# Scores of two units back to back in heads 0 to 5 of a differential-attention layer

**Trace summary.** The page is one execution under the profiler, slowest core; times in us unless marked ns, Lnnn a source line. Parts: engine busy times, 40 slices in busy tenths (PEclk is TensorE's granted clock), DMA queues, the critical chain, the costliest instruction groups (busy, mean ns, idle before and its releaser), DMA issues.

```text
span 2034.3 us, 37516 instructions; the slowest of 8 cores (2020.9 to 2034.3 us)
## 1 busy us (share of the span) xinstructions
PE 1838.1 (90%) x14575; PEld 1068.3 (53%) x14744; DVE 733.4 (36%) x1494; ACT 472.9 (23%) x739; POOL 228.2 (11%) x246
## 2 busy tenths in 40 slices
PE   0869889988988976799999999999999999999997
PEld 0536567666667654444455444444545454544443
DVE  2544334244344344343202332415050514233226
ACT  1534434444443444322100000000000000000022
POOL 1054212021121121000100000000000000000000
PEclk9979999999999987899999999999999999999999
DMA  9756846376484479910975473645544535446204
GB/s 198 189 107 101 99 54 81 47 77 76 49 87 60 55 93 168 193 40 1 146 82 58 67 83 51 75 65 60 84 61 64 83 43 83 55 70 83 43 1 186
DMA packets 270387, 168.78 MB, mean 83 GB/s; under 512 B 138161, under 2 KB 258993, under 8 KB 265208
## 3 DMA queue, kind: packets, MB, share of 16 engines
q0 software_dynamic: 240112, 114.06, 47.7%
q1 hardware_dynamic: 30104, 52.31, 8.1%
HBM read 258.94 MB, written 21.45 MB: 138 GB/s over the span
## 4 chain that ended last, share of the span: by engine, by line
PE 79%; DVE 7%; DMA 6%; issue 4%; ACT 2%; POOL 1%; DVEq 0%; SPq 0%; ACTq 0%; POOLq 0%
PE score L911 17%; PE score L914 17%; PE bank L946 16%; PE bank L645 6%; PE score L865 3%; PE bank L865 3%; PE bank L620 3%; DMA vc<-cv 2%; PE bank L790 2%; DMA wkv<-w_in 2%; PE bank L630 2%; PE bank L668 1%; PE score L745 1%; DMA xs<-xin 1%; POOL ut L1625 1%
## 5 line engine op out<-in xcount | busy, mean ns | idle before, releaser
L911 PE MATMUL score<-abT,wgu 128*128 128x512 bf16 (+1 forms) x2078 | 361.0, 325 | 5.0 <-issue 1.9
L914 PE MATMUL score<-abT,wgu 128*128 128x512 bf16 (+1 forms) x2069 | 362.3, 325 | 2.3
L946 PE MATMUL bank<-wd,actT 128*128 128x512 bf16 x1551 | 341.7, 379 | 6.9 <-issue 3.3
L1505 DVE TENSOR_TENSOR actT<-score,sgt 128x512 bf16<-128x512 f32 x132 | 73.7, 558 | 615.2 <-ACT sgt L1143 615.2
L1529 DVE TENSOR_TENSOR hres<-bank,hres 128x512 f32<-128x512 f32 x360 | 247.9, 691 | 85.1 <-PE bank L946 84.9
L1143 ACT ACTIVATE sgt<-score 128x512 f32<-128x512 f32 x132 | 64.8, 491 | 904.6 <-PE score L914 904.6
L911 PEld LDWEIGHTS score<-abT,wgu 128*128 128x128 bf16 x2112 | 178.2, 98 | 174.0 <-issue 2.2
L914 PEld LDWEIGHTS score<-abT,wgu 128*128 128x128 bf16 x2112 | 178.9, 98 | 166.1
L946 PEld LDWEIGHTS bank<-wd,actT 128*128 128x128 bf16 x1584 | 154.3, 98 | 191.2 <-issue 6.7
L1039 ACT ACTIVATE pt<-score,cols 128x1024 bf16<-128x1024 f32 x96 | 106.5, 1114 | 161.7 <-PE score L745 96.4
L645 PE MATMUL bank<-w,xO 128*128 128x128 bf16 x1792 | 113.2, 221 | 4.4 <-DVE kv L1391 2.3
(11 more groups left out here) (262 smaller groups left out, 1677.5 us busy)
## 6 DMA issues: line engine op xcount, KB each, us to landing
wgu<-w_gate POOLq DMA_DIRECT2D x22, 1024.0 KB, 14.1
wgu<-w_up POOLq DMA_DIRECT2D x22, 1024.0 KB, 18.4
wd<-w_down POOLq DMA_DIRECT2D x11, 2048.0 KB, 15.0
xs<-xin SPq DMA_DIRECT2D x18, 1024.0 KB, 10.6
w<-w_in POOLq DMA_DIRECT2D x30, 512.0 KB, 8.4
hres<-xin SPq DMA_DIRECT2D x9, 1024.0 KB, 10.9
y<-hres SPq DMA_DIRECT2D x9, 1024.0 KB, 3.9
ktm<-ck POOLq DMA_DIRECT2D x16, 512.0 KB, 6.1
```

Source lines behind the costliest of these rows:

```text
L911: mm = pe.matmul(bkf(bA)[:, 0:n], lhsT=wgu[pair % 2][:, c, 0, sub * 128:(sub + 1) * 128], rhs=n2T[:, c, c0:c0 + n], start=(c == 0), stop=( ...
L914: mm = pe.matmul(bkf(bB)[:, 0:n], lhsT=wgu[pair % 2][:, c, 1, sub * 128:(sub + 1) * 128], rhs=n2T[:, c, c0:c0 + n], start=(c == 0), stop=( ...
L946: mm = pe.matmul(bkf(b), lhsT=actT[g % 2][:, i, tt * 128:(tt + 1) * 128], rhs=wd[g % 2][:, i, cb * 512:(cb + 1) * 512], start=(x == 0), st ...
L1505: dve.tensor_tensor(out=actT[g % 2][:, i, c0:c0 + n], in0=bkf(b)[:, 0:n], in1=sgt[k[0] % 2][:, 0:n], op=ALU.mult).then_inc(free[b], 1)
```

**Timings so far.**

| what | value |
|---|---|
| time, median of 3 (2036.93 to 2304.82) | 2038.53 us |
| profiled execution, its time / span of its slowest core | 2035.38 us / 2034.3 us |
| spans of the 8 cores | 2020.9 to 2034.3 us |
| TensorE busy (matmuls) over the span | 1838.1 us, 90% |
| VectorE / ScalarE / GpSimd busy | 733.4 / 472.9 / 228.2 us |
| share of TensorE in the chain that ended last | 79% |
| 340 to 420 us (80 us): TensorE / VectorE / ScalarE busy | 72.83 / 29.71 / 33.54 us |
| 580 to 660 us (80 us): TensorE / VectorE / ScalarE busy | 72.72 / 29.84 / 32.85 us |

**Reference program.**

```python
a = jax.nn.softmax(logits, axis=-1)             # logits: (b, heads, 2, queries, keys)
wts = a[:, :, 0] - lam * a[:, :, 1]
o = jnp.einsum('bhqk,bkhe->bqhe', wts, v)
o = _rmsnorm(o, g_subln, SUBLN_EPS) * (1.0 - lambda_init)
```

**Change tried.**

`PAIRED_HEADS = 6`. In these heads an even unit's place in the list now puts out the scores of the two units after next (n + 2 and n + 3) in a row, then its own weighted sums, then its fill; the odd unit puts out its fill and then its weighted sums. Before, each unit put out the scores of the next one, its fill, and its weighted sums. At the end of such a head the fill that must be done comes ahead of the scores at each even unit from which scores reach into the next head. The last step of a head's output ("ob") moves one unit later. Heads 6 and 7 keep the order of before, but for "ob".

```diff
--- before.py
+++ after.py
@@ -222,6 +222,8 @@
 ARRIVAL_FIRST = (5, 6, 7, 8)
 LAST_MIX = 15
 AFTER_MIX = (1, 1, 1, 1, 2, 3)
+PAIRED_HEADS = 6
+OB_AT_UNIT = 1
 HEAD_SHARE = (1.0, 1.0, 1.0, 1.0, 1.0, 1.0, 0.3, 0.0)
 
 
@@ -240,39 +242,54 @@
             turns.setdefault(h * NU + 8, []).append(("ot", h - 1, 1))
     share = [HEAD_SHARE[n // NU] * (2.5 if UNITS[n % NU][0] == "p" and UNITS[n % NU][2] == 0 or n % NU == NU - 5 else 1.0) for n in range(8 * NU)]
     whole = sum(share)
-    orders = {}
+    orders = {h: [] for h in range(8)}
     given, at = 0, 0
+    scored = [0]
+
+    def scores_to(n, out):
+        while scored[0] < min(n, 8 * NU):
+            h, k = scored[0] // NU, scored[0] % NU
+            out.append(("S", h, k))
+            scored[0] += 1
     for n in range(8 * NU):
         h, k = n // NU, n % NU
-        out = orders.setdefault(h, [])
-        if k == 0:
-            if h < 7:
-                out.append(("bl", h + 1))
-            if h == 0:
-                out.append(("S", 0, 0))
+        out = orders[h]
+        if k == 0 and h < 7:
+            out.append(("bl", h + 1))
+        if n == 0:
+            scores_to(2, out)
         goal = total * sum(share[:n + 1]) / whole
+        paired = h < PAIRED_HEADS
+        crossing = k == NU - 1 or paired and n % 2 == 0 and n + 4 > (h + 1) * NU
         border = []
         while at < len(fill):
             lab, cost = fill[at]
             g = lab[1]
-            must = g == h + 1 and k == NU - 1
+            must = g == h + 1 and crossing
             may = h >= (g - 1 if lab[0] == "q" else g - 2)
             if not may or (given >= goal and not must):
                 break
             border.append(lab)
             given += cost
             at += 1
-        ahead = [("S", h + (k + 1) // NU, (k + 1) % NU)] if n + 1 < 8 * NU else []
+        turned = turns.get(n, [])
+        if crossing:
+            out += border
+            border = []
+        if not paired:
+            scores_to(n + 2, out)
+        elif n % 2 == 0:
+            scores_to(n + 4, out)
         if k == 0 and h > 0:
-            ahead.append(("rs", h - 1))
-        turned = turns.get(n, [])
-        if k == NU - 1:
-            out += turned + border + ahead
+            out.append(("rs", h - 1))
+        if k == OB_AT_UNIT and h > 0:
+            out.append(("ob", h - 1))
+        if paired and n % 2 == 0:
+            out.append(("PV", h, k))
+            out += turned + border
         else:
-            out += ahead + turned + border
-        out.append(("PV", h, k))
-        if k == 0 and h > 0:
-            out.append(("ob", h - 1))
+            out += turned + border
+            out.append(("PV", h, k))
     assert at == len(fill)
     return orders
```

**Effect.** Change in run time: +2.2%.

| what | before | changed |
|---|---|---|
| time, median | 2037.9 us | 2084.05 us (2080.67 to 2085.18) |
| ratio, 95% interval | | 1.0225, 1.0205 to 1.0245 |
| profiled execution: span of its slowest core | 2034.3 us | 2082.7 us |
| heads 0 to 5 (first scores to the sixth head's variance) | 479.1 us | 525.3 us |

The change made the kernel slower by 2.25%, 46 us. In the profiled executions, whose spans differ by 48.4 us, 46.2 lie in heads 0 to 5; behind them both kernels take 1308 us, and ahead of them the changed one is 2.3 us late, though the order there is the same.

A forecast was written before the change was run, and what follows sets the result against it. The prediction took heads 0 to 5 to be bounded by TensorE's order of work. Added waits of 30 us, less 15 us from fewer tile changes, with fill waits at zero, gave +15 us: 2053 us, range 2030 to 2082.

The forecast's parts named there:

- The wait for the output banks: Heads 0 to 5: TensorE waits for VectorE's differences, 9 us a head in heads 0, 2, 4, plus two borders; together 30 us.
- a wait was priced at its own length: Heads 0, 2 and 4: each "l" unit's wait entered the sum as 3.3 - 0.55 = 2.8 us, three times a head.
- The other waits: Heads 0 to 5: fill-bank waits, 11.3 us for kv copies in the largest row, may shift either way; counted as zero.
- two fills in a row meet two banks: Heads 0 to 5: two consecutive fills also use two banks, so their waits may shift either way; counted as zero.
- What the pairing brings: Heads 0 to 5: fewer changes between 64-row and 128-row tiles on TensorE, 75 pairs at 0.2 us, 15 us back.
- the likeliest outcome: Whole kernel: time within 2% of before, chance 0.87; slower by over 2% had 0.11, faster by over 2% 0.02.

**Why the prediction was wrong.**

**Why the change cost 46 us, in one line.** In heads 0, 2 and 4 the weighted sums that write the output banks anew now come right behind the pair of scores, with no projection work between them and the sums before, while VectorE needs 3.2 us to empty the banks. TensorE waited 28.8 us more for them, and in or right behind seven of the nine long waits its clock fell to half and stayed there for some microseconds. With the fill put back ahead of those sums alone the kernel took 2049.7 us instead of 2084.05; with the fill ahead of the sums in all even units it took 2029.18 us, 8.8 us less than the kernel before (2038.0).

**The wait for the output banks: right.** The prediction put TensorE's added waits for VectorE's two differences at 30 us, nearly all in heads 0, 2 and 4. The trace has nine waits of 2.5 to 2.8 us and three of up to 1.1 in those heads, and three of up to 1.6 where heads 2, 4 and 6 begin: 30.9 us, against 2.1 before.

**The step that failed: a wait was priced at its own length.** The sum had no term for the clock. Over heads 0 to 5 the half clock took 31.7 us of TensorE's time, against 12.5 before (busy time times one minus the granted clock), so the missing term was 19 us, more than the whole predicted loss of 15. That the waits caused it is shown, not only seen side by side: with the nine long ones filled by repeated scores, a work that brings nothing, the kernel fell from 2084.05 to 2066.24 us, and the loss to the half clock from 31.7 to 14.3 us. With the fill put back ahead of the sums that take the output banks anew, and nowhere else, the loss was 18.4 us; with the fill ahead of the sums in all even units it was 12.2, that of before. The trace of before gave a reason to look. Behind a wait of 2.68 us for a fill bank its clock, the third number from the end of the lower two rows, was 0.50 as well:

```profile
334.75 1.01 PE L715 MATMUL bank<-ident_b,ktm 128*128 128x128 bf16 x8 [2.68 <-DVE kcT L1411]
```

```profile
334.00:336.00 2.00, 1.25 (x13) 1.28 (x14) 1.62 (x7) 0.00 (x0) 0.00 (x0) 0.50 1.53 120
336.00:338.00 2.00, 2.00 (x21) 2.00 (x20) 1.34 (x7) 0.00 (x0) 0.00 (x0) 0.50 1.48 141
```

The Trainium skill, "TensorE: Matmul & The Clock Gate", section "HAM oscillation — how this bites in real kernels", describes a kernel that idles between groups of matmuls and so begins each group cold. The trace of the changed kernel agrees in kind, with 1.00 before a wait of 2.63 us in head 4 and 0.50 in the 4 us that follow.

**The other waits: counted as zero, in truth 8.7 us net.** The waits for the fill banks rose from 39.8 to 44.4 us. Three waits of 7 us, at the starts of heads 1, 3 and 5, came in: there the sums of units 0 and 1 follow each other with no fill between, and VectorE does nine normalizing operations (2.4 us) and two differences (3.9 us) before it copies a fill bank out. Other waits for these banks shrank, which hid most of it. With the fill ahead of the sums at this one unit the kernel took 2069.9 us, 14 us less, in two executions; 11.2 of the 14 us lie in heads 0 to 5. A second part, 5.3 us, was in no term of the prediction: scores that wait for ScalarE's exps, 3.3 us of it at the very first units, where before no scores waited. The rest is small rows that shrank. The prediction argued that two fills in a row meet two banks; the cause was the queue of the engine that empties them.

**What the pairing brings: little more than half of what was said.** 75 pairs at an estimated 0.2 us made 15 us. With idle time and clock at the level of before, the paired scores alone gave 8.8 us (2038.0 to 2029.18), 0.11 to 0.12 us a pair; the work at full clock is 8 to 10.5 us less in the paired kernels. Eight scores in a row hold the engine 0.54 us, twice four hold it 0.66: 0.12 us a pair, which is all of the gain. The other 0.1 us a pair can be seen at the sums, but not in the total: with fill first in all even units, eight sums hold the engine 0.46 us with fill behind them (median of 36) and 0.55 with scores behind (median of 45). Where that time went again is not settled. The Trainium skill, "TensorEngine Tiling (Array Packing)", section "Key Properties", says that a change of the tiling mode drains the engine. The gain of 8.8 us fits that in kind; no run here takes the drain apart from the rest.

**The sum.** Predicted: 30 + 0 - 15 = 15 us, 2053 us, at most 2082. Measured in the stage: 28.8 + 8.7 + 19.2 - 10.5 = 46.2 us. The direction and the wait for the output banks were right, the size of the whole was not; and as it is 2.25%, the likeliest outcome (within 2%, 0.87) did not come either. Without the clock term the same ledger gives 27 us and would have stayed in the range.

**What to carry to other kernels.**

When an order of work is changed, look for each bank that is written anew and for what the engine does between its last use and the new one: the fill that hid the emptying engine is the first thing that a regrouping takes away. Price a wait of TensorE from the granted clock of the stretches behind similar waits in the same trace, not by its length alone: here 37.5 us of idle time carried 19.2 us of slow clock. Where one engine empties banks in order, look at what stands ahead of the copy in its queue. And one step of a regrouping can be kept without the other: scores in pairs with the fill ahead of every unit's sums took 2029.18 us, against 2038.0 before the change and 2084.05 with the whole of it.

**What the runs showed of the hardware.**

- Waits of 2.5 to 2.8 us could take TensorE's granted clock from 1.00 (2.4 GHz) to 0.50 (1.2 GHz) on the profiled core of the changed kernel: it fell at seven of the nine, and at six of them the very sums behind the wait ran at half clock (1.02 us shown for the group, against 0.62). Behind one of 2.63 us in head 4 dense work went on at 0.50 for some 6 us.
- Redundant scores (matmuls over 64 rows, on the two halves of the rows in turn) held the clock at 1.00 over all nine of these waits, and with that extra work, 16.4 us of it, the kernel was 18 us faster than the changed one (2066.24 against 2084.05 us).
